# The square of the feed-forward hidden layer taken from PSUM banks in a float32 transformer kernel, 1 core of Trainium2

## The chip, the core and the metric

The kernel runs on one NeuronCore of one Trainium2 chip. The metric is the device time of one execution in microseconds (us). The profile names the engines PE (TensorE; PEld is its weight load), DVE (VectorE), ACT (ScalarE), POOL (GpSimd) and SP (SyncE, which issues the loads). SBUF is the on-chip memory that all engines reach, PSUM the accumulator memory of eight banks of 128 x 512 float32.

## What is computed

Two mixer blocks are applied to 256 tokens of width 1024, and a gated feed-forward layer ends the second one:

```python
def squared_relu_mlp(h, w1, w2):
    return jnp.square(jax.nn.relu(h @ w1)) @ w2
...
        h = modulate(rms_norm(x, norm2_g[l]), sh2, sc2)
        x = x + g2[:, None, :] * squared_relu_mlp(h, w_ff1[l], w_ff2[l])
    return rms_norm(x, norm_f_g)
```

The hidden width is 4096. Everything is float32. The change lies in `jnp.square(jax.nn.relu(h @ w1))`.

## The kernel before, in words

Values lie feature by feature: 128 features on the partitions, 256 tokens along the free dimension. TensorE works on operands in the form fp32r. To keep float32 precision each operand is split in two: a high part (the value rounded to fp32r) and a low part (the value less its high part). A product is then three matmuls: high by high, low weight by high value, high weight by low value.

**Weights** come from HBM in units of 128 x 2048. For each unit SP loads a raw slot; ScalarE writes its high part to a `w_hi` slot (`passing`, L1367, one instruction); GpSimd writes the low part over the raw values (`low`, L641, four instructions of 128 x 512 each, both inputs in SBUF). There are six raw slots and five high slots at this stage, and a slot is filled again only when TensorE has done the product that read it. TensorE waits (`weight`) for two of the four GpSimd quarters of a unit before it starts on it, and for all four at its middle (`second_half`). The names `w_hi_a`, `w_hi_b`, `w_lo_a`, `w_lo_b`, `probT` and `arena` in the rows are further slots of the same kind.

**The first feed-forward product** has 16 groups `f1_0` to `f1_15` of 256 hidden features, one weight unit and 48 matmuls each, into one of three PSUM banks `proj`. The first two are made around a norm and lie elsewhere; from the third on (i = 2 to 15) they are plain. For each group ScalarE takes the relu out of the bank into `tmp` (SBUF) and frees the bank, then writes the square's high part to `hid_hi`; VectorE squares `tmp` in place (L2363) and writes the square less its high part to `hid_lo` (L2365). All of `tmp`, `hid_hi` and `hid_lo` are in SBUF. ScalarE's queue holds, for each group in this order: the high part of a weight unit some groups ahead, the relu, the square.

**The second product** has 8 groups `f2_0` to `f2_7` of 128 output features; each contracts over all 4096 hidden features, from two units (`f2_0a`, `f2_0b`) and with 96 matmuls. In `features` the calls of `weight` for both units stand ahead of the group's first matmul, so `f2_0` starts when two quarters of `f2_0b` are done. Within it the hidden groups are read in order, so the last one (`f1_15`'s) is wanted by the 90th of the 96 matmuls.

Order on every engine is the order in the program. Engines meet at counting semaphores only. The two PSUM banks `scores` (`sc[0]`, `sc[1]`) are not used any more once `f1_0` and `f1_1` have been read from them.

Of the kernel before, what the change touches and what calls it, by code (L numbers as in the profile page):

```python
# [5 lines left out]
F32 = mybir.dt.float32  # L6
F32R = mybir.dt.float32r
ALU = mybir.AluOpType
ACT = mybir.ActivationFunctionType
# [297 lines left out]
def mixer_kernel(nc, a, out):  # L307
    ctx = ExitStack()
    with ctx:
        sems = {}  # L310

        def sem(name):
            if name not in sems:
                sems[name] = ctx.enter_context(nc.semaphore(name))
            return sems[name]

        def sb(name, shape, dt=F32):
            return ctx.enter_context(nc.sbuf_tensor(name, shape, dt))

        def over(name, under, at, shape):  # L320

            return nc.alloc_sbuf_tensor_at(name, shape, F32R, offset=nc.lookup_mloc(under).addr + 4 * at)
# [4 lines left out]
        def fl(ap):  # L327
            return ap.rearrange("p k t -> p (k t)")
# [27 lines left out]
        tmp = sb("tmp", [P, 2, 512])  # L356
# [69 lines left out]
        hid_hi = over("hid_hi", arena, 0, [P, 32, S])  # L426
        hid_lo = over("hid_lo", arena, 8192, [P, 32, S])
# [39 lines left out]
        sc = [ctx.enter_context(nc.psum_tensor(f"scores{i}", [P, 512], F32)) for i in range(2)]  # L467
# [30 lines left out]
        def bank(name):  # L498
            return pp[BANK_OF[name]]
# [4 lines left out]
        def pair_shift(i, j):  # L504

            return stat[:, i, 16 + j:17 + j]
# [5 lines left out]
        def evacuated(name):  # L512

            return bank_free[BANK_OF[name]], USES[name] + 1

        def free_of(name):
            return bank_free[BANK_OF[name]]
# [830 lines left out]
        def _(act):  # L1348
# [22 lines left out]
            def ready(name, ahead=True):  # L1371
                if ahead:
                    passing(name)
                act.wait_ge(proj_ready, GROUP_AT[name] + 1)
                return bank(name)

            def copy_out(name, dst, fn=ACT.Copy, scale=1.0):
                b = ready(name)
                nc.scalar.activation(dst, b[:], fn, scale=scale).then_inc(free_of(name), 1)  # L1379
# [80 lines left out]
            two = lambda t, i: fl(t[:, 2 * i:2 * i + 2])  # L1460
# [268 lines left out]
            for i in range(16):  # L1729
                if i < 2:  # L1730
                    passing(f"f1_{i}")
                    for j in range(2):
                        act.wait_ge(sem("pair_scaled"), 4 + 2 * i + j + 1)
                        r = tmp[:, i, S * j:S * j + S]
                        nc.scalar.activation(r, r, ACT.Relu, bias=pair_shift(i, j)).then_inc(sem("pair_shifted"), 1)
                    act.wait_ge(sem("pair_shifted"), 4 + 2 * i + 2)
                else:
                    act.wait_ge(sem("hid_ready"), i - 1)
                    copy_out(f"f1_{i}", tmp[:, i % 2], fn=ACT.Relu)
                    act.wait_ge(*evacuated(f"f1_{i}"))  # L1740
                nc.scalar.activation(two(hid_hi, i), tmp[:, i % 2], ACT.Square).then_inc(sem("hid_high"), 1)  # L1741
            for i in range(8):
                passing(f"f2_{i}")
                stream_squares(i, i + 1, f"f2_{i}")
# [11 lines left out]
        def _(dve):  # L1756
            own = Steps(dve, "dve_step")
            V = nc.vector

            def ready(name):  # L1760
                dve.wait_ge(proj_ready, GROUP_AT[name] + 1)
                return bank(name)
# [221 lines left out]
            two = lambda t, i: fl(t[:, 2 * i:2 * i + 2])  # L1984
# [209 lines left out]
            for v, pos in enumerate(("c_pos_k", "c_pos_v")):  # L2194
                for g in range(2):
                    src = pairs[:, v, g, :]
# [137 lines left out]
            for name in BRANCHES:  # L2334
                i = int(name[2])
# [22 lines left out]
                gained_low("x3", gain2, i, f"wo2_{i}")  # L2358
            stream_norm("x3", gain2[:], shift=24, pair=lambda i: tmp[:, i])
            for i in range(16):  # L2360
                r = tmp[:, i % 2]
                dve.wait_ge(sem("hid_high"), i + 1)
                own.did(V.tensor_tensor(r, r, r, ALU.mult))  # L2363
                own.settle()
                V.tensor_tensor(two(hid_lo, i), r, two(hid_hi, i).bitcast(F32), ALU.subtract).then_inc(sem("hid_ready"), 1)  # L2365
            for k in range(KD):
                gated(xT[:, k, :], ready(f"f2_{k}")[:, 0:S], k, 40).then_inc(free_of(f"f2_{k}"), 1)
                if k % 2:
# [117 lines left out]
```

## Time and profile before

| | |
|---|---|
| time, median of 3 runs | 920.67 us (920.03 to 921.87) |
| time of the profiled execution | 918.58 us |
| its span (first to last instruction) | 916.8 us |
| TensorE busy | 888.8 us, 97% |
| GpSimd busy | 620.4 us, 68% |
| VectorE, ScalarE busy | 429.2 us (47%), 444.1 us (48%) |
| mean granted TensorE clock | 0.994 of full speed |

All times of day in the text are microseconds from the start of the span. The first feed-forward product runs from about 731 to 810.6, the second from 814 to 908. Busy time counts an engine as busy while an instruction is in it, whether it moves or is held up inside. The difference between the profiled execution's time and its span (1.8 us) lies before the first and behind the last instruction.

### The profile page before, as it was taken

To read this page: it belongs to the slowest core of one execution; us is meant where nothing else is said; L and a number is where in the kernel's file an instruction comes from. 1 tells how busy PE (TensorE), PEld (TensorE's weight loads), DVE (VectorE), ACT (ScalarE), POOL (GpSimd) and SP (SyncE) were. 2 spreads that over 40 slices of the span, in tenths; PEclk is the share of its full clock that TensorE was granted. 3 is DMA by queue.
4 is the path that set the end of the run, shared out by engine and by line. 5 is a ranking of instruction groups with operands and counts; after the bars stand their busy time and mean duration, and the time that the engine had idled before them with its cause. 6 is when DMAs were issued, how large, how long until landed. Compare 5 with 4: busy or idle time off the path is not lost.

```text
span 916.8 us, 16544 instructions
## 1 busy us (share of the span) xinstructions
PE 888.8 (97%) x6840; PEld 828.4 (90%) x6840; DVE 429.2 (47%) x901; ACT 444.1 (48%) x654; POOL 620.4 (68%) x485
## 2 busy tenths in 40 slices
PE   6999999999998999999999999999999999989997
PEld 5898888998777999878988899999999999989996
DVE  3998665203875476873464223231134674531001
ACT  3434664444656453344345447676426675523330
POOL 0766466850000669889776777768889899999880
PEclk9999999999999999999999999999999999999999
DMA  9844548861420279587666435445536555535421
GB/s 346 339 152 162 206 170 329 297 233 39 167 93 1 92 296 395 215 348 274 229 229 206 164 139 178 144 143 185 192 137 266 192 187 188 193 115 184 184 92 46
DMA packets 27906, 177.60 MB, mean 194 GB/s; under 512 B 3080, under 2 KB 5780, under 8 KB 7480
## 3 DMA queue, kind: packets, MB, share of 16 engines
q1 hardware_dynamic: 26248, 174.35, 52.3%
q10 hardware_dynamic: 1584, 2.20, 0.7%
q8 instruction: 54, 0.88, 0.4%
q14 instruction: 20, 0.16, 0.0%
HBM read 174.95 MB, written 3.43 MB: 195 GB/s over the span
## 4 chain that ended last, share of the span: by engine, by line
PE 78%; POOL 9%; DVE 5%; ACT 3%; DMA 2%; issue 2%; ACTq 0%; DVEq 0%; SPq 0%
PE proj L727 15%; PE proj L729 15%; PE proj L730 15%; POOL w_lo L641 7%; PE proj L702 5%; PE proj L763 3%; PE proj L1003 3%; PE proj L810 2%; PE proj L811 2%; PE proj L808 2%; DMA raw<-in_weights 2%; POOL w_lo_b L641 1%; POOL w_lo_a L641 1%; PE mixed L955 1%; PE proj L1078 1%
## 5 line engine op out<-in xcount | busy, mean ns | idle before, releaser
L641 POOL TENSOR_TENSOR w_lo<-raw,w_hi 128x512 fp32r<-128x512 f32 (+2 forms) x336 | 429.3, 1313 | 217.7 <-ACT w_hi L1367 217.7
L729 PE MATMUL proj<-parts,w_lo 128*128 128x256 f32 x952 | 266.3, 280 | 0.6 <-POOL w_lo L641 0.6
L727 PE MATMUL proj<-parts,w_hi 128*128 128x256 f32 x904 | 257.2, 285 | 0.2 <-ACT arena L1392 0.2
L730 PE MATMUL proj<-parts,w_hi 128*128 128x256 f32 x904 | 252.5, 279 | 0.0
L1367 ACT ACTIVATE w_hi<-raw 128x2048 fp32r<-128x2048 f32 (+2 forms) x84 | 158.9, 1894 | 115.3 <-DMA raw<-in_weights 62.1
L729 PEld LDWEIGHTS proj<-parts,w_lo 128*128 128x128 f32 x952 | 179.1, 188 | 1.6 <-POOL w_lo L641 0.8
L727 PEld LDWEIGHTS proj<-parts,w_hi 128*128 128x128 f32 x904 | 169.9, 188 | 2.3 <-issue 1.6
L730 PEld LDWEIGHTS proj<-parts,w_hi 128*128 128x128 f32 x904 | 170.3, 188 | 0.0
L641 POOL TENSOR_TENSOR w_lo<-arena,w_hi 128x512 fp32r<-128x512 f32 x36 | 48.8, 1391 | 43.2 <-ACT w_hi L1367 43.1
L727 PE MATMUL proj<-hid_hi,w_hi 128*128 128x256 f32 x160 | 46.2, 288 | 3.5 <-POOL w_lo L641 3.5
L729 PE MATMUL proj<-hid_hi,w_lo 128*128 128x256 f32 x160 | 45.7, 285 | 0.0
L730 PE MATMUL proj<-hid_lo,w_hi 128*128 128x256 f32 x160 | 45.6, 285 | 0.0
L1379 ACT ACTIVATE arena<-proj 128x512 f32<-128x512 f32 x32 | 18.9, 596 | 54.3 <-PE proj L730 37.5
L808 PE MATMUL proj<-w_hi,parts 128*128 128x512 f32 x112 | 45.1, 402 | 0.0
L810 PE MATMUL proj<-w_lo,parts 128*128 128x512 f32 x112 | 44.4, 396 | 0.6 <-POOL w_lo L641 0.6
L811 PE MATMUL proj<-w_hi,parts 128*128 128x512 f32 x112 | 44.3, 395 | 0.0
L2350 DVE SCALAR_TENSOR_TENSOR xT<-proj,mod,xT 128x256 f32<-128x256 f32 x8 | 3.9, 484 | 85.8 <-PE proj L730 85.8
L1419 ACT ACTIVATE wide<-xT 128x512 f32<-128x512 f32 (+1 forms) x16 | 8.0, 520 | 68.8 <-DVE xT L2350 59.8
L641 POOL TENSOR_TENSOR w_lo<-raw,w_hi_a 128x512 fp32r<-128x512 f32 x28 | 37.7, 1378 | 4.0 <-ACT w_hi_a L1367 4.0
L2363 DVE TENSOR_TENSOR tmp<-tmp 128x512 f32<-128x512 f32 x16 | 20.8, 1302 | 32.1 <-ACT hid_hi L1741 32.1
L763 PE MATMUL proj<-parts,w_hi 128*128 128x256 f32 x192 | 35.2, 283 | 0.5 <-DVE parts L2031 0.4
L727 PEld LDWEIGHTS proj<-hid_hi,w_hi 128*128 128x128 f32 x160 | 30.8, 192 | 3.6 <-issue 3.6
(385 smaller groups left out, 2111.8 us busy)
## 6 DMA issues: line engine op xcount, KB each, us to landing
raw<-in_weights SPq DMA_DIRECT2D x104, 1024.0 KB, 5.1
arena<-in_weights SPq DMA_DIRECT2D x35, 1024.0 KB, 6.3
wide<-in_weights SPq DMA_DIRECT2D x9, 1024.0 KB, 6.8
probT<-in_weights SPq DMA_DIRECT2D x8, 1024.0 KB, 5.2
dil_lines<-dil_line SPq DMA_DIRECT2D x1, 2304.0 KB, 14.2
raw<-in_weights SPq DMA_DIRECT2D x3, 512.0 KB, 6.1
dil_bias<-dil_lines SPq DMA_DIRECT2D x1, 1536.0 KB, 9.9
xT<-in_x SPq DMA_DIRECT2D x2, 512.0 KB, 5.8
```

What stands on the lines that cost most here:

```text
L641: nc.gpsimd.tensor_tensor(lo_slots[RAW_AT[n]][:, at], raw_slots[RAW_AT[n]][:, at], hi_slots[HI_AT[m]][:, at].bitcast(F32), ALU.subtract).t ...
L702: last = nc.tensor.matmul(b[:, S * j:S * j + S], w[:, k, P * j:P * j + P], src[:, k, :], start=first, stop=done and (k == ks[-1] if not wa ...
L727: nc.tensor.matmul(dst, whi, h, start=first, stop=False)
L729: nc.tensor.matmul(dst, wlo, h, start=False, stop=False)
L730: last = nc.tensor.matmul(dst, whi, lo[:, k, :], start=False, stop=stop)
L763: last = nc.tensor.matmul(pair["banks"][i][:, S * j:S * j + S], w[low][:, k, P * j:P * j + P], parts[:, part, k, :], start=fresh, stop=fin ...
L808: nc.tensor.matmul(banks[t], parts[:, 0, kk, at], whi[:, k, :], start=kk == 0, stop=False)
L810: nc.tensor.matmul(banks[t], parts[:, 0, kk, at], wlo[:, k, :], start=False, stop=False)
L811: last = nc.tensor.matmul(banks[t], parts[:, 1, kk, at], whi[:, k, :], start=False, stop=kk == KD - 1)
L1003: last = nc.tensor.matmul(dst, w[:, k, c:c + P], src[:, k, :], start=k == 0, stop=k == KD - 1)
L1367: nc.scalar.activation(hi_slots[HI_AT[m]][:, 0:kt * w], raw_slots[RAW_AT[n]][:, 0:kt * w], ACT.Copy) \
L2363: own.did(V.tensor_tensor(r, r, r, ALU.mult))
```

## The change

For the groups i = 2 to 15, VectorE now makes the square itself: it reads the product's PSUM bank again, takes the maximum with 0 and multiplies by `tmp` (the relu), and writes the square to the PSUM bank `scores`. It frees the product's bank, which the relu did before. ScalarE's second instruction is now a copy of that square (Copy in place of Square, from `scores` in place of `tmp`), and VectorE's subtraction reads `scores` in place of `tmp`. There is a new semaphore `hid_relu`: VectorE waits for the relu, ScalarE for VectorE's square. The groups 0 and 1 are as before. No instruction is added or taken away on any engine.

```diff
                     act.wait_ge(sem("hid_ready"), i - 1)
-                    copy_out(f"f1_{i}", tmp[:, i % 2], fn=ACT.Relu)
+                    nc.scalar.activation(tmp[:, i % 2], ready(f"f1_{i}")[:], ACT.Relu).then_inc(sem("hid_relu"), 1)
                     act.wait_ge(*evacuated(f"f1_{i}"))
-                nc.scalar.activation(two(hid_hi, i), tmp[:, i % 2], ACT.Square).then_inc(sem("hid_high"), 1)
+                src = tmp[:, i] if i < 2 else sc[i % 2][:]
+                nc.scalar.activation(two(hid_hi, i), src, ACT.Square if i < 2 else ACT.Copy).then_inc(sem("hid_high"), 1)
...
             for i in range(16):
-                r = tmp[:, i % 2]
-                dve.wait_ge(sem("hid_high"), i + 1)
-                own.did(V.tensor_tensor(r, r, r, ALU.mult))
-                own.settle()
-                V.tensor_tensor(two(hid_lo, i), r, two(hid_hi, i).bitcast(F32), ALU.subtract).then_inc(sem("hid_ready"), 1)
+                r, name = tmp[:, i % 2], f"f1_{i}"
+                if i < 2:
+                    square = r
+                    dve.wait_ge(sem("hid_high"), i + 1)
+                    own.did(V.tensor_tensor(r, r, r, ALU.mult))
+                    own.settle()
+                else:
+                    square = sc[i % 2][:]
+                    dve.wait_ge(sem("hid_relu"), i - 1)
+                    V.scalar_tensor_tensor(square, bank(name)[:], 0.0, r, ALU.max, ALU.mult).then_inc(free_of(name), 1)
+                    dve.wait_ge(sem("hid_high"), i + 1)
+                V.tensor_tensor(two(hid_lo, i), square, two(hid_hi, i).bitcast(F32), ALU.subtract).then_inc(sem("hid_ready"), 1)
```

VectorE's queue at the groups i = 1, 2 and 3, before and then changed, with the semaphore that each row waits for:

```order
L2363 TENSOR_TENSOR tmp<-tmp 128x512 [waits hid_high]
L2365 TENSOR_TENSOR hid_lo<-tmp,hid_hi 128x512 [waits dve_step]
L2363 TENSOR_TENSOR tmp<-tmp 128x512 [waits hid_high]
L2365 TENSOR_TENSOR hid_lo<-tmp,hid_hi 128x512 [waits dve_step]
L2363 TENSOR_TENSOR tmp<-tmp 128x512 [waits hid_high]
L2365 TENSOR_TENSOR hid_lo<-tmp,hid_hi 128x512 [waits dve_step]
```

```order
L2366 TENSOR_TENSOR tmp<-tmp 128x512 [waits hid_high]
L2373 TENSOR_TENSOR hid_lo<-tmp,hid_hi 128x512 [waits dve_step]
L2371 SCALAR_TENSOR_TENSOR scores<-proj,tmp 128x512 [waits hid_relu]
L2373 TENSOR_TENSOR hid_lo<-scores,hid_hi 128x512 [waits hid_high]
L2371 SCALAR_TENSOR_TENSOR scores<-proj,tmp 128x512 [waits hid_relu]
L2373 TENSOR_TENSOR hid_lo<-scores,hid_hi 128x512 [waits hid_high]
```

From the third group on, VectorE's square stands ahead of ScalarE's high part instead of behind it, and neither VectorE instruction has two inputs in SBUF any more. ScalarE's queue at i = 3 and 4, before and then changed (the `w_hi` rows are high parts of weight units ahead; `bank_free` counts the bank's releases):

```order
L1367 ACTIVATE w_hi<-probT 128x2048 [waits raw_in4,proj_ready,hid_ready]
L1379 ACTIVATE tmp<-proj 128x512 [waits proj_ready]
L1741 ACTIVATE hid_hi<-tmp 128x512 [waits bank_free2]
L1367 ACTIVATE w_hi<-raw 128x2048 [waits raw_in3,proj_ready,hid_ready]
L1379 ACTIVATE tmp<-proj 128x512 [waits proj_ready]
L1741 ACTIVATE hid_hi<-tmp 128x512 [waits bank_free1]
```

```order
L1367 ACTIVATE w_hi<-probT 128x2048 [waits raw_in4,proj_ready,hid_ready]
L1739 ACTIVATE tmp<-proj 128x512 [waits proj_ready]
L1742 ACTIVATE hid_hi<-scores 128x512 [waits bank_free2]
L1367 ACTIVATE w_hi<-raw 128x2048 [waits raw_in3,proj_ready,hid_ready]
L1739 ACTIVATE tmp<-proj 128x512 [waits proj_ready]
L1742 ACTIVATE hid_hi<-scores 128x512 [waits bank_free1]
```

The rows keep their places. The release that `hid_hi` waits for came from ScalarE's own relu and now comes from VectorE, and the next `w_hi` row is queued behind it.

## Rows read from the trace of the kernel before

**Rows 1.** The page: busy per engine, and the chain's shares.

```profile
PE 888.8 (97%) x6840; PEld 828.4 (90%) x6840; DVE 429.2 (47%) x901; ACT 444.1 (48%) x654; POOL 620.4 (68%) x485
...
PE 78%; POOL 9%; DVE 5%; ACT 3%; DMA 2%; issue 2%; ACTq 0%; DVEq 0%; SPq 0%
```

**Rows 2.** Waits, 735 to 816: who for whom, us in total, times, longest.

```profile
DVE tmp L2363 <- ACT hid_hi L1741: 32.1, 15, 3.3
...
PE proj L727 <- POOL w_lo L641: 3.5, 1, 3.5
POOL w_lo L641 <- ACT w_hi_b L1367: 0.7, 1, 0.7
```

**Rows 3.** TensorE in order of time: start, length, [idle before].

```profile
810.32 0.28 PE L730 MATMUL proj<-parts,w_hi_b 128*128 128x256 f32 x1
814.06 0.55 PE L727 MATMUL proj<-hid_hi,w_hi 128*128 128x256 f32 x1 [3.46 <-POOL w_lo L641]
```

**Rows 4.** The chain that ended last, 757 to 815: start, length, what.

```profile
757.18 23.70 POOL w_lo L641 x16
...
793.13 20.68 POOL w_lo L641 x14
814.06 0.55 PE proj L727
```

**Rows 5.** GpSimd in order of time; a weight unit is x4.

```profile
744.38 6.41 POOL L641 TENSOR_TENSOR w_lo_b<-arena,w_hi 128x512 fp32r<-128x512 f32 x4
...
810.86 5.86 POOL L641 TENSOR_TENSOR w_lo<-raw,w_hi 128x512 fp32r<-128x512 f32 x4
816.69 5.02 POOL L641 TENSOR_TENSOR w_lo_b<-arena,w_hi 128x512 fp32r<-128x512 f32 x4
```

**Rows 6.** GpSimd and VectorE groups, 658.1 to 674: form, count | busy, mean ns.

```profile
L641 POOL TENSOR_TENSOR w_lo<-raw,w_hi 128x512 fp32r<-128x512 f32 x12 | 15.0, 1302 | 3.4 <-ACT w_hi L1367 3.4
...
L2341 DVE TENSOR_TENSOR arena<-proj,arena 128x512 f32<-128x512 f32 x3 | 2.1, 692 | 14.9 <-PE proj L730 14.9
```

**Rows 7.** The same two engines, 687.2 to 692.2.

```profile
L641 POOL TENSOR_TENSOR w_lo<-raw,w_hi 128x512 fp32r<-128x512 f32 x3 | 5.2, 1743 | 0.0
...
L2031 DVE TENSOR_TENSOR parts<-arena,parts 128x512 fp32r<-128x512 f32 x3 | 5.2, 1781 | 0.0
```

**Rows 8.** VectorE groups of the whole run, by form.

```profile
L2365 DVE TENSOR_TENSOR hid_lo<-tmp,hid_hi 128x512 fp32r<-128x512 f32 x16 | 25.7, 1609 | 0.5
...
L2363 DVE TENSOR_TENSOR tmp<-tmp 128x512 f32<-128x512 f32 x16 | 20.8, 1302 | 32.1 <-ACT hid_hi L1741 32.1
L2257 DVE SCALAR_TENSOR_TENSOR scores<-arena,sq,scores 128x512 f32<-128x512 f32 x25 | 16.9, 751 | 1.1 <-DMA arena<-in_weights 1.1
```

**Rows 9.** Four stretches: busy (instructions), granted clock, DMA share, GB/s.

```profile
core 0: us, PE busy (x) PEld busy (x) DVE busy (x) ACT busy (x) POOL busy (x), PEclk, DMA share, GB/s
658.10:674.00 15.90, 15.90 (x137) 15.90 (x137) 1.67 (x3) 5.76 (x3) 15.90 (x13) 1.00 0.33 127
742.50:810.60 68.10, 68.10 (x578) 67.89 (x576) 38.41 (x26) 37.59 (x37) 68.10 (x46) 1.00 0.54 186
813.90:817.30 3.40, 3.24 (x15) 3.27 (x16) 0.46 (x1) 0.00 (x0) 3.40 (x3) 0.50 0.24 101
817.40:820.80 3.40, 3.40 (x30) 3.40 (x30) 0.00 (x0) 0.00 (x0) 3.40 (x4) 1.00 0.00 0
```

**Rows 10.** VectorE's first op behind each second product.

```profile
827.27 0.48 DVE L2350 SCALAR_TENSOR_TENSOR xT<-proj,mod,xT 128x256 f32<-128x256 f32 x1 [12.91 <-PE proj L730]
838.69 0.48 DVE L2350 SCALAR_TENSOR_TENSOR xT<-proj,mod,xT 128x256 f32<-128x256 f32 x1 [10.94 <-PE proj L730]
```

**Rows 11.** ScalarE in order of time, one unit.

```profile
793.64 0.60 ACT L1379 ACTIVATE tmp<-proj 128x512 f32<-128x512 f32 x1 [2.63 <-PE proj L730]
794.27 0.63 ACT L1741 ACTIVATE hid_hi<-tmp 128x512 fp32r<-128x512 f32 x1
794.80 1.90 ACT L1367 ACTIVATE w_hi<-raw 128x2048 fp32r<-128x2048 f32 x1
```

## The prediction

> **What bounds the kernel now.** I read the page first. TensorE is busy 97% of the span and holds 78% of the chain that ended last; the next engine in it is GpSimd with 9% [rows 1]. So TensorE bounds nearly everywhere, and a change away from it can only give back what TensorE waits for. I then read the waits of the stage that the diff touches, 735 to 816. VectorE waits for ScalarE's high part 32.1 us in 15 waits, but that is idle time of an engine with time to spare. TensorE has one wait in the whole stage: 3.5 us for GpSimd's low part [rows 2]. TensorE in order of time shows the place: the last matmul of `f1_15` starts at 810.32 and the first of `f2_0` at 814.06, idle 3.46 us before it, released by L641 [rows 3]. The chain of waits tells how this delay came about: it runs over GpSimd's low parts without a break (16 instructions from 757.18, 14 from 793.13) and comes to TensorE only at 814.06 [rows 4]. All through this stage GpSimd is the engine that is late, and TensorE lives on the lead that it had at the start, until `f2_0` asks for two units at once.
>
> How late, the timeline of GpSimd tells. The unit that starts at 744.38 is `f1_6`'s, the one at 810.86 is `f2_0b`'s; between them lie 11 units (`f1_6` to `f1_15`, and `f2_0a`), so one takes (810.86 - 744.38) / 11 = 6.04 us. The unit at 816.69, behind VectorE's last subtraction, takes 5.02 [rows 5]. TensorE's own period is 5.65 us (48 matmuls; 578 of them in 68.1 us is 0.118 each [rows 9]). GpSimd loses 0.4 us on TensorE per unit, and would gain 0.6 if it ran at 5.02.
>
> **Why GpSimd is slow here.** Two stretches of an earlier stage answer it. From 658.1 to 674 three VectorE instructions of 128x512 run with one input from a PSUM bank and one from SBUF (L2341): they take 692 ns, and the twelve GpSimd instructions around them 1302 ns on average [rows 6]. From 687.2 to 692.2 VectorE runs subtractions with both inputs in SBUF (L2031): 1781 ns each, and GpSimd's take 1743 ns [rows 7]. So a VectorE instruction with two SBUF inputs costs the GpSimd instruction beside it 1743 - 1302 = 0.44 us, and one with a PSUM input costs nothing that these rows show. The stage of the change has two of the costly kind per group, L2363 (1302 ns) and L2365 (1609 ns) [rows 8]; 2 x 0.44 = 0.88 of the 1.02 us that a unit is slower.
>
> **The change part by part, i = 2 to 15.**
>
> *VectorE's square* (L2363, two SBUF inputs) becomes one instruction with a PSUM input, an SBUF input and a PSUM output. No row has exactly that at this width beside GpSimd. The nearest are L2341 with 692 ns [rows 6], and L2257, which reads and writes the `scores` banks, with 751 ns [rows 8]. I take 0.75. Below 0.69 nothing points, above I bound it by the slowest two-input row, 1.78 [rows 7]. It lies on no path that sets the end.
>
> *VectorE's subtraction* reads `scores` in place of `tmp`: 0.69 by L2341 [rows 6], at most the 1.6 of now [rows 8].
>
> *GpSimd* then has no costly neighbour. A unit takes 5.02 [rows 5]. From 744.38 it needs 11 x 5.02 + 2.5 (two quarters of `f2_0b`) = 57.7 us, so it could release `f2_0` at 802.1. TensorE wants it at 810.32 + 0.12 = 810.44. The lead is 8.3 us. The groups 0 and 1 keep their two-SBUF instructions; these run before about 742 and lie outside the count. It is enough that a unit falls to (810.44 - 2.5 - 744.38) / 11 = 5.78 us, that is, that 0.26 of the 1.02 us goes. Even if one of the two VectorE instructions went on blocking, 5.02 + 0.51 = 5.53 would do. So this gain has a ceiling, and it is reached with room.
>
> *ScalarE* has to wait for VectorE's square between relu and copy. Behind its copy the `w_hi` high part is queued, and GpSimd waits for that. Now the relu, the square and the high part take from 793.64 to 796.70, after 2.63 us idle [rows 11]. The wait adds 0.75 plus two hand-offs of some 0.05, and the copy costs the 0.60 of the relu in place of 0.63. So the high part of `f2_0b` ends at about 797.5 in place of 796.7, and GpSimd, which must not start before, would have two quarters at 800.0: still 10 us ahead of 810.44. ScalarE's work per group rises from 3.1 to 3.9 us, inside a period of 5.65.
>
> *The product's bank* is freed by VectorE: relu 0.6 and square 0.75 after the product ends, 1.4 us in place of 0.6. With three banks it is wanted again two products later, 11.3 us. Cost nothing; it would begin to cost with VectorE some 10 us late.
>
> *`hid_lo` of group 15* comes earlier if anything; `f2_0` wants it at its 90th matmul, 10 us after its start.
>
> **The sum.** First term, the wait: `f2_0` starts at 810.44 in place of 814.06, 3.62 us. Second term, the clock. Behind the idle stretch the rows show the granted TensorE clock at 0.50, the 1.2 GHz level: 15 matmuls between 813.9 and 817.3, against 30 in the next 3.4 us at 1.00 (2.4 GHz) [rows 9]. From its first matmul at 814.06 to VectorE's first instruction behind it at 827.27, `f2_0` takes 13.21 us; the next product takes 838.69 - 827.27 = 11.42 [rows 10]. Of the 1.79 us between them about 0.2 is the tail from the last matmul to VectorE (a matmul lasts 0.28 us and the next starts after 0.12 [rows 3, 9]), which is in the first number only; 1.6 us is the clock's. Before the idle stretch, with TensorE busy, the clock is 1.00 [rows 9], so without the stretch I expect no fall. Together 3.62 + 1.6 = 5.2 us. Behind `f2_0` all is paced by TensorE: loads, high and low parts of the later units wait for products to end, and move with them. No third term.
>
> The span of 916.8 becomes 911.6, and the profiled execution's own 918.58 becomes 913.4. The three runs' median is 920.67, 2.1 us over the profiled execution; the difference has no row, so I take the 5.2 off the median: 915.5 us.
>
> **The rivals.**
> - *The clock falls anyway* (5%): the wait is gone, but `f2_0` still has a half-speed stretch. Then 920.67 - 3.6 = 917.1. Against it: 1.00 all through 742.5 to 810.6 [rows 9].
> - *The change doesn't do what it says* (7%): the new VectorE instructions hold GpSimd up as the old ones do, because the multiply with a PSUM output is another form than L2341. Then a unit stays at 6.0 and the wait stays: 920 to 921. The rows for it would be a GpSimd instruction of 1.74 us beside L2371; against it stand the 1302 ns beside L2341 [rows 6], which is the very form of the subtraction, and that alone would do.
> - *Slower* (5%): TensorE writes PSUM while VectorE now reads one bank and writes another, and would be held up meanwhile. If it stood still for all of the new instruction, 14 x 0.75 = 10.5 us are lost and 5.2 won: 926.0. It decides from 5.2 / 14 = 0.37 us per group. Against it: between 658.1 and 674, with VectorE and ScalarE reading PSUM banks, TensorE did 137 matmuls in 15.9 us, 8.6 per us, as between 742.5 and 810.6 (8.5) [rows 9].
>
> The Trainium skill, page "SBUF — State Buffer", section "SBUF: two separate sides", says that VectorE and GpSimd share one port pair, and that a VectorE instruction takes it, whole and exclusively, when it has two SBUF inputs and GpSimd reads SBUF. By that rule it is the number of SBUF inputs that counts and not the operation, so the second rival is wrong and the wait goes; rows 6 and 7 agree for TENSOR_TENSOR, and no row shows it for the new operation. The Trainium skill, page "PSUM — Partial Sum Buffer", section "PSUM bank collisions raise a hardware error", says that the hardware does not stall two engines at PSUM; by it the third rival's 10.5 us would be 0, and the trace's matmul rate agrees.
>
> **How the numbers follow.** The forecast as summed has 83%. Its own range is 914.0 to 917.0: the runs before spread from 0.6 below to 1.2 above their median, and the clock's term could be 1.3 to 1.8. With part of the first rival the range is 913.8 to 918.2. 0.2% is 1.8 us, about what a measurement of this kernel can tell from no change. Faster by more: the forecast but for a stray median, and the first rival, 0.87. Within: the second rival, 0.08. Slower: 0.05.
>
> **What would show it.** Right: in the profile after, TensorE has no wait for L641 at the border, GpSimd's units from 744 on take 5.0 us with waits for `w_hi` between them, the granted clock is 1.00 from 731 to the end of the second product, L2371 takes about 750 and L2373 about 690 ns, and `f2_0` is as long as `f2_1`. Wrong: GpSimd instructions of 1.7 us beside L2371 or L2373; a TensorE idle row at the border for another reason; fewer than 8.4 matmuls per us in the first product.

## The result, and the profile after

| | before | after |
|---|---|---|
| time, median of 21 executions each | 918.47 us (916.46 to 921.87) | 913.58 us (911.34 to 923.03) |
| ratio, 95% interval | | 0.9948 (0.9929 to 0.9967) |
| profiled execution, its span | 918.58, 916.8 us | 914.18, 912.4 us |

The change makes the kernel 4.9 us faster by the medians, 4.8 by the ratio. The forecast was 5.2 us less, which is a ratio of 0.9944. The forecast time of 915.5 is 1.9 us too high. The measured one lies 0.4 us under the forecast's own range (914.0 to 917.0) and 0.2 us under the wider one with a part of the first rival (913.8 to 918.2). The 5.2 had been taken off 920.67, a median of three executions, and the kernel before has 918.47 over 21.

The page of the kernel after, the rows that answer to [rows 1]:

```profile
PE 886.5 (97%) x6840; PEld 826.9 (91%) x6840; DVE 405.8 (44%) x901; ACT 443.4 (49%) x654; POOL 608.0 (67%) x485
...
PE 88%; DVE 4%; ACT 3%; DMA 2%; issue 1%; POOL 1%; ACTq 0%; DVEq 0%; SPq 0%
```

GpSimd has left the chain: 9% of it became 1%, and TensorE's share rose from 78 to 88%. VectorE has lost 23.4 us of busy time with the same 901 instructions. The waits from 731 to 816 (who for whom: us in total, times, longest):

```profile
DVE scores L2371 <- ACT tmp L1739: 43.0, 13, 3.6
ACT tmp L1739 <- PE proj L730: 20.8, 11, 1.9
ACT hid_hi L1742 <- DVE scores L2371: 11.0, 14, 1.0
DVE hid_lo L2373 <- ACT hid_hi L1742: 9.3, 14, 0.7
```

TensorE's wait of [rows 2] is not in the list any more. The new waits are short ones between ScalarE and VectorE, and nobody waits for them at the end. TensorE in order of time (start, length) at the border of the two products:

```profile
811.18 0.28 PE L730 MATMUL proj<-parts,w_hi_b 128*128 128x256 f32 x1
811.30 0.28 PE L727 MATMUL proj<-hid_hi,w_hi 128*128 128x256 f32 x1
```

`f2_0` now follows at the pitch of 0.12 us; in [rows 3] it followed after 3.74. GpSimd in order of time, a unit is x4, idle time before it in brackets:

```profile
744.87 5.06 POOL L641 TENSOR_TENSOR w_lo_b<-arena,w_hi 128x512 fp32r<-128x512 f32 x4
...
795.01 10.05 POOL L641 TENSOR_TENSOR w_lo<-raw,w_hi 128x512 fp32r<-128x512 f32 x8
805.03 5.02 POOL L641 TENSOR_TENSOR w_lo_b<-arena,w_hi 128x512 fp32r<-128x512 f32 x4
810.02 5.04 POOL L641 TENSOR_TENSOR w_lo_a<-probT,w_hi_a 128x512 fp32r<-128x512 f32 x4
815.34 5.05 POOL L641 TENSOR_TENSOR w_lo<-raw,w_hi_b 128x512 fp32r<-128x512 f32 x4 [0.29 <-ACT w_hi_b L1367]
826.23 5.05 POOL L641 TENSOR_TENSOR w_lo<-raw,w_hi 128x512 fp32r<-128x512 f32 x4 [5.84 <-ACT w_hi L1367]
```

The twelfth unit from 744.87 on, which is `f2_0b`'s, begins at 800.0 (the second half of the row at 795.01) in place of 810.86 in [rows 5]: 11 units in 55.2 us, 5.02 each. Its first two quarters are done 8.8 us before TensorE asks. By 826 GpSimd is so far ahead that it waits 5.84 us for a high part. VectorE's and ScalarE's instructions of a group, first VectorE's two by form (count | busy, mean ns | idle before) in 731 to 816, then ScalarE in order of time:

```profile
L2371 DVE SCALAR_TENSOR_TENSOR scores<-proj,tmp 128x512 f32<-128x512 f32 x14 | 9.8, 698 | 43.0 <-ACT tmp L1739 43.0
L2373 DVE TENSOR_TENSOR hid_lo<-scores,hid_hi 128x512 fp32r<-128x512 f32 x14 | 9.7, 692 | 9.3 <-ACT hid_hi L1742 9.3
```
```profile
794.50 0.60 ACT L1739 ACTIVATE tmp<-proj 128x512 f32<-128x512 f32 x1 [1.93 <-PE proj L730]
795.87 0.60 ACT L1742 ACTIVATE hid_hi<-scores 128x512 fp32r<-128x512 f32 x1 [0.77 <-DVE scores L2371]
796.36 1.91 ACT L1367 ACTIVATE w_hi<-raw 128x2048 fp32r<-128x2048 f32 x1
```

The hand-over from ScalarE to VectorE and back costs 0.77 us of ScalarE's time, and it comes out of the 2.63 us that ScalarE was idle before [rows 11]. The granted clock in three stretches (busy and count of PE, PEld, DVE, ACT, POOL; then clock, DMA share, GB/s), and VectorE's first instruction behind the first two of the second products:

```profile
742.50:810.60 68.10, 68.10 (x580) 68.10 (x579) 18.00 (x26) 38.34 (x38) 68.10 (x55) 1.00 0.54 186
811.30:814.70 3.40, 3.40 (x31) 3.40 (x30) 1.39 (x2) 2.44 (x3) 3.40 (x3) 1.00 0.63 195
814.80:818.20 3.40, 3.40 (x31) 3.40 (x30) 0.00 (x0) 0.46 (x1) 3.11 (x4) 1.00 0.24 99
```
```profile
823.01 0.48 DVE L2351 SCALAR_TENSOR_TENSOR xT<-proj,mod,xT 128x256 f32<-128x256 f32 x1 [8.82 <-PE proj L730]
834.27 0.48 DVE L2351 SCALAR_TENSOR_TENSOR xT<-proj,mod,xT 128x256 f32<-128x256 f32 x1 [10.78 <-PE proj L730]
```

The stretches behind the border are at 1.00 with 31 matmuls in 3.4 us, where [rows 9] had 0.50 and 15. `f2_0` takes 823.01 - 811.30 = 11.71 us, against 13.21 before [rows 10].

The spans differ by 916.8 - 912.4 = 4.4 us, but the last matmul of `f1_15` starts at 811.18 here and at 810.32 in [rows 3]: 0.86 us was lost before that point. From there on the kernel after is 4.4 + 0.86 = 5.26 us shorter.

### The profile page after: what moved, and what is told of

Read it like the earlier page. It is cut to its first block, busy times and chain, and to the rows that moved or that the text cites. A ratio compares the mean times of both kernels' runs of the same rounds, so it can differ in the third digit from the quotient of the medians.

```text
span 912.4 us, 16544 instructions
## 1 busy us (share of the span) xinstructions
PE 886.5 (97%) x6840; PEld 826.9 (91%) x6840; DVE 405.8 (44%) x901; ACT 443.4 (49%) x654; POOL 608.0 (67%) x485
## 4 chain that ended last, share of the span: by engine, by line
PE 88%; DVE 4%; ACT 3%; DMA 2%; issue 1%; POOL 1%; ACTq 0%; DVEq 0%; SPq 0%
PE proj L727 18%; PE proj L729 18%; PE proj L730 18%; PE proj L702 5%; PE proj L763 3%; PE proj L1003 2%; PE proj L810 2%; PE proj L811 2%; PE proj L808 2%; DMA raw<-in_weights 2%; PE mixed L955 1%; POOL w_lo L641 1%; PE proj L1078 1%; PE transposed L926 1%; PE mixed L938 1%
## 5 line engine op out<-in xcount | busy, mean ns | idle before, releaser
L727 PEld LDWEIGHTS proj<-parts,w_hi 128*128 128x128 f32 x904 | 169.9, 188 | 2.9 <-issue 2.1
L730 PEld LDWEIGHTS proj<-parts,w_hi 128*128 128x128 f32 x904 | 170.3, 188 | 0.0
L763 PEld LDWEIGHTS proj<-parts,w_hi 128*128 128x128 f32 x192 | 29.8, 188 | 2.5 <-issue 2.5
L730 PEld LDWEIGHTS proj<-hid_lo,w_hi 128*128 128x128 f32 x160 | 30.2, 189 | 0.0
```

The source lines that it names most:

```text
L727: nc.tensor.matmul(dst, whi, h, start=first, stop=False)
L730: last = nc.tensor.matmul(dst, whi, lo[:, k, :], start=False, stop=stop)
L763: last = nc.tensor.matmul(pair["banks"][i][:, S * j:S * j + S], w[low][:, k, P * j:P * j + P], parts[:, part, k, :], start=fresh, stop=fin ...
```

## The experiments

**The border wait, removed in another way.** If the gain is the border wait and nothing else, the kernel before, with each group of the second product waiting for its second unit only when it comes to read it, should gain the same.

```diff
-            def weight(u):
+            def weight(u, wait=True):
...
-                pe.wait_ge(lo_ready, 4 * m + 2)
+                if wait:
+                    pe.wait_ge(lo_ready, 4 * m + 2)
...
-                        whi, wlo = weight(u)
+                        whi, wlo = weight(u, name[:2] != "f2")
...
+                    if name[:2] == "f2" and in_unit == 0:
+                        pe.wait_ge(lo_ready, 4 * SPLIT_AT[u] + 2)
```

> The kernel before, with one edit: a group of the second product waits for its second weight unit when it comes to it, not ahead of its first matmul. VectorE's work is untouched. Border theory (the only thing that the change could give back is TensorE's wait ahead of f2_0, with the clock's fall behind it): GpSimd's units stay at 6.0 us from 744 to 810, but TensorE has no idle stretch at the border, because f2_0b's first two quarters (done at about 813.8) are wanted only 5.65 us after 810.4; about 5.2 us faster than before, as much as the change. Rival (the gain of the change comes from the shorter VectorE and ScalarE work itself): no wait of VectorE or ScalarE is shortened here, so the time is that of before within 1 us.

Measured: 922.7 us against 920.15 for the kernel before on the same chip, ratio 1.0014 (0.9995 to 1.0034). No gain. The trace has the border matmuls in step (TensorE, then VectorE and GpSimd in order of time, then the waits from 814 to 880):

```profile
811.20 0.28 PE L733 MATMUL proj<-parts,w_hi_b 128*128 128x256 f32 x1
811.32 0.28 PE L730 MATMUL proj<-hid_hi,w_hi 128*128 128x256 f32 x1
```
```profile
835.26 17.49 DVE L2139 TENSOR_TENSOR wide<-wide 128x256 f32<-128x256 f32 x1 [0.48 <-ACT wide L1422]
```
```profile
847.52 4.94 POOL L641 TENSOR_TENSOR w_lo_b<-arena,w_hi_a 128x512 fp32r<-128x512 f32 x4
855.87 1.28 POOL L641 TENSOR_TENSOR w_lo_a<-probT,w_hi_b 128x512 fp32r<-128x512 f32 x1 [3.40 <-ACT w_hi_b L1370]
```
```profile
PE sums L842 <- DVE wide L2139: 7.1, 1, 7.1
```

So the border wait went, and one of 7.1 us took its place 41 us later. VectorE's addition of two squares for the last norm (L2139, two inputs in SBUF, of 128x256; before, at L2136, it took 2.37 us there) stood 17.49 us in the engine. GpSimd ran without a pause meanwhile; the addition ended at 852.75, behind the start of GpSimd's first pause at 852.46. TensorE's column sum needed it and waited. The granted clock fell to half speed during the wait and stayed there for about 4.4 us behind its end (0.50 from 852.8 to 856.2, 0.85 over the next 3.4 us).

That gives a second edit: the same addition with one of its inputs in a PSUM bank, so that it doesn't have two in SBUF.

```diff
-                stream_squares(i, i + 1, f"f2_{i}")
+                stream_squares(i, i + 1, f"f2_{i}", (sc[0], sc[1], pt)[i // 2][:, 0:S] if i % 2 and i < KD - 1 else None)
...
+                    if name == "xf":
+                        b = (sc[0], sc[1], pt)[i][:, 0:S]
                     V.tensor_tensor(a, a, b, ALU.add).then_inc(sem("sq_folded"), 1)
```

The kernel before with this edit alone, with both edits, and unchanged, and the kernel after with this edit alone:

> The kernel before, with the second product's three folds of squares (VectorE, 128x256, two SBUF inputs) taking one input from a PSUM bank: ScalarE writes the squares 1, 3 and 5 there. Everything else as before. Starved-fold theory (in part of the executions of before GpSimd, late from the first product, runs without a break when the first fold is due, and VectorE, and behind it TensorE's column sums, wait until it pauses): the runs above 920 us become rare; the profile keeps the border wait of 3.5 us and the half-speed stretch; median 917 to 918.5, still 4 to 5.5 us over the changed kernel. Rival (the spread of before has nothing to do with the fold): the same median and spread as before.

> Both edits on the kernel before: the second weight unit is waited for when it is come to, and the folds take one input from PSUM. VectorE's work in the first product is untouched, with two SBUF inputs, and GpSimd stays at 6.0 us per unit. Border theory: no wait of TensorE at the border or at the fold, the time of the changed kernel within 1.5 us. Rival (there is more in the change than the border wait and what follows it): some us over the changed kernel.

> The kernel before once more, for another profiled execution. Starved-fold theory: an execution over 920 us shows VectorE's first fold (128x256) in flight for much longer than the 2.4 us of the first profile and a wait of TensorE's column sums; one of 917 to 918 us does not. Rival: the slower executions differ by half-speed stretches alone.

> The changed kernel with the folds from PSUM. In its profile GpSimd pauses for 1.2 us beside the first fold, so the fold waits little: no difference to the changed kernel within 1 us in the median; fewer runs above 916 us if the starved fold makes those.

Measured, against 919.37 us for the kernel before on the same chip:

| kernel | median | ratio (95%) |
|---|---|---|
| before, the addition from PSUM | 919.12 us | 1.0003 (0.9977 to 1.0029) |
| before, the later wait and the addition from PSUM | 913.8 us | 0.9944 (0.9931 to 0.9958) |
| before, unchanged | 919.43 us | 1.0011 (0.9993 to 1.0028) |
| after, the addition from PSUM | 911.76 us | 0.9934 (0.9915 to 0.9952) |

The second row is the result of the change without a single touch on the square. In its trace (VectorE behind `f2_1`; GpSimd, 742.5 to 810.6 by form and in order of time):

```profile
833.92 0.48 DVE L2356 SCALAR_TENSOR_TENSOR xT<-proj,mod,xT 128x256 f32<-128x256 f32 x1 [10.78 <-PE proj L733]
834.86 0.42 DVE L2142 TENSOR_TENSOR wide<-wide,scores 128x256 f32<-128x256 f32 x1 [0.46 <-ACT scores L1423]
```
```profile
L641 POOL TENSOR_TENSOR w_lo<-raw,w_hi 128x512 fp32r<-128x512 f32 x12 | 17.8, 1512 | 0.0
```
```profile
787.73 5.92 POOL L641 TENSOR_TENSOR w_lo_a<-probT,w_hi 128x512 fp32r<-128x512 f32 x4
```

GpSimd is as slow as before, the addition takes 0.42 us in place of 17.49, and no wait of TensorE for GpSimd or for the addition is left. From the start of `f1_15`'s last matmul (810.84) to the end of the program's last one (906.64) this kernel takes 95.80 us, as the kernel after does, and the kernel before 101.08. So the border wait, with what follows it on the clock, is shown to be the whole gain, and what a slow GpSimd costs depends on where somebody first waits for it. The first row of the table says that the addition's 2.4 us in the kernel before cost nothing that can be measured, and its executions spread as widely (916.28 to 928.2), which speaks against the idea that a held-up addition makes the kernel before spread.

**One part alone.** The prediction says that even one of the two costly VectorE instructions removed would do (5.53 us per unit). First the subtraction alone, the square still from two SBUF inputs but written to the bank (an edit of the kernel before); then the square alone, from its bank but written to `tmp` (an edit of the kernel after):

```diff
+                square = r if i < 2 else sc[i % 2][:]
                 dve.wait_ge(sem("hid_high"), i + 1)
-                own.did(V.tensor_tensor(r, r, r, ALU.mult))
+                own.did(V.tensor_tensor(square, r, r, ALU.mult))
...
-                V.tensor_tensor(two(hid_lo, i), r, two(hid_hi, i).bitcast(F32), ALU.subtract).then_inc(sem("hid_ready"), 1)
+                V.tensor_tensor(two(hid_lo, i), square, two(hid_hi, i).bitcast(F32), ALU.subtract).then_inc(sem("hid_ready"), 1)
```

> Half of the change: from the third group on VectorE's multiply still has two inputs in SBUF but writes to the PSUM bank, and the subtraction reads it there; ScalarE still squares the relu and frees the bank. Port theory (each VectorE instruction with two SBUF inputs costs GpSimd about 0.44 us, one with a PSUM input nothing): GpSimd's units fall to about 5.5 us, under TensorE's 5.65, so the border wait is gone all the same and the time is that of the full change, 5.2 us under before, within 1. If the gain went in proportion to the contention removed, it would be half, 2.6 us.

```diff
-                src = tmp[:, i] if i < 2 else sc[i % 2][:]
+                src = tmp[:, i % 2]
...
-                    square = sc[i % 2][:]
+                    square = r
```

> The other half of the change: VectorE makes the square from the bank and frees it, as in the change, but writes it to SBUF; ScalarE copies it and VectorE subtracts from there, with two SBUF inputs. Port theory: GpSimd's units at about 5.5 us, no border wait, the time of the change within 1 us. Proportional gain: half, 2.6 us under before.

Measured: the subtraction alone 912.44 us, ratio 0.9911 (0.9884 to 0.9937); the square alone 914.5 us, ratio 0.9908 (0.9886 to 0.993). That is 7.7 and 9.1 us under the kernels before beside them, more than the 5.2 within 1 that was expected; the times themselves are within 1.2 us of the change's 913.58, and it is the kernel before that stood high there, at 920.15 and 923.55. Neither trace has a border wait, and in both the stage from `f1_15`'s last matmul to the program's last takes 95.80 us. First the kernel with the subtraction alone, then the other, VectorE by form and a GpSimd unit:

```profile
L2364 DVE TENSOR_TENSOR scores<-tmp 128x512 f32<-128x512 f32 x13 | 16.9, 1304 | 38.1 <-ACT hid_hi L1741 38.1
L2366 DVE TENSOR_TENSOR hid_lo<-scores,hid_hi 128x512 fp32r<-128x512 f32 x13 | 9.0, 691 | 0.4
```
```profile
755.23 5.49 POOL L641 TENSOR_TENSOR w_lo<-raw,w_hi 128x512 fp32r<-128x512 f32 x4
```
```profile
L2373 DVE TENSOR_TENSOR hid_lo<-tmp,hid_hi 128x512 fp32r<-128x512 f32 x14 | 18.3, 1307 | 9.1 <-ACT hid_hi L1742 9.1
L2371 DVE SCALAR_TENSOR_TENSOR tmp<-proj,tmp 128x512 f32<-128x512 f32 x13 | 9.0, 691 | 32.7 <-ACT tmp L1739 32.7
```
```profile
756.37 5.49 POOL L641 TENSOR_TENSOR w_lo<-raw,w_hi 128x512 fp32r<-128x512 f32 x4
```

In either, units start 5.44 to 5.51 us apart, 5.47 on average, against 5.02 in the kernel after: one two-SBUF instruction per group costs 0.45 us per unit, whichever of the two it is and wherever it writes. It also settles what the prediction's 2 x 0.44 = 0.88 left open of the 1.02 us. The 11 units from 744.38 to 810.86 in [rows 5] last 66.5 us, 11.3 more than 11 of 5.02, and 24 two-SBUF instructions of VectorE start in them: 0.47 each. The prediction took two per unit, but a unit that is slower than TensorE's period of 5.65 meets more than two.

**Is it the SBUF inputs, or VectorE's time?** The changed kernel, with two VectorE multiplies more per group (their result is not used): once `tmp` by `tmp`, once the idle other `scores` bank by `tmp`.

```diff
+                    for _ in range(2):
+                        dve.wait_ge(*evacuated(name))
+                        own.settle()
+                        own.did(V.tensor_tensor(r, r, r, ALU.mult))
```

> The change, with two more VectorE multiplies per group from the third on, both inputs in SBUF, results not used. Port theory: GpSimd's units are at 5.02 + 2 x 0.44 = 5.9 to 6.0 us again, the border wait is back (3 to 4 us) with a half-speed stretch behind it: the time of before within 1.5 us. Rival (the new order of square and high part, or the new place of the bank's release, brings the gain): the time of the change, as these two are kept.

```diff
+                        own.did(V.tensor_tensor(r, sc[(i + 1) % 2][:], r, ALU.mult))
```

> As the kernel with two more multiplies per group, but these read one input from an idle PSUM bank. VectorE does the same number of instructions of the same size. Port theory: GpSimd's units stay at 5.0 us, no border wait, the time of the change within 1 us. Rival (VectorE's sheer amount of work or its later hand-over makes the difference): the time of the kernel with two SBUF multiplies more, some 5 us over the change.

Measured: with two SBUF inputs 922.13 us, ratio to the kernel before 1.0021 (0.9999 to 1.0042); with one from PSUM 913.72 us, ratio 0.9926 (0.9898 to 0.9954). VectorE by form and TensorE's waits in the first, VectorE by form in the second:

```profile
L2375 DVE TENSOR_TENSOR tmp<-tmp 128x512 f32<-128x512 f32 x26 | 38.3, 1472 | 1.8
```
```profile
PE proj L727 <- POOL w_lo L641: 3.5, 1, 3.5
```
```profile
L2375 DVE TENSOR_TENSOR tmp<-scores,tmp 128x512 f32<-128x512 f32 x26 | 18.0, 692 | 1.8
```

The same number of instructions, operation, size and place: with two SBUF inputs GpSimd's unit is back at 5.95 to 6.40 and the whole gain is gone; with one from PSUM the unit stays at 5.05 to 5.09 and nothing is lost. The Trainium skill says in "SBUF — State Buffer", section "SBUF: two separate sides", that VectorE takes the port pair that it shares with GpSimd when both of its inputs come from SBUF and GpSimd reads SBUF. These runs agree: the multiply and the subtraction slow GpSimd with two SBUF inputs and don't with one from PSUM. SCALAR_TENSOR_TENSOR was run here in its PSUM form alone, which doesn't. The price, 0.47 us for each such instruction, is less than the 0.69 us of the shortest L2363 in the kernel before.

**What a wait at the border costs.** The changed kernel with a wait put back: `f2_0` starts behind the last `hid_lo`, or behind the last relu; and the changed kernel unchanged beside them.

```diff
-                wait = (lambda k: pe.wait_ge(sem("hid_ready"), k // 2 + 1)) if i == 0 else None
+                wait = (lambda k: pe.wait_ge(sem("hid_ready"), 16)) if i == 0 else None
```

> The change, with f2_0's first matmul made to wait for the last hidden group's low part. That is done at 814.2 in the changed kernel's profile, f2_0 began at 811.3: an idle stretch of 2.8 us at the border with no delay of GpSimd. Clock theory (an idle stretch of this length is followed by a stretch at 1.2 GHz that costs TensorE about 1.6 us more than the idle time): a granted clock of 0.50 behind it, and 4.4 us over the change. Rival (the fall at the border was no consequence of the idle time): clock 1.00, 2.8 us over the change.

```diff
+                if i == 0:
+                    pe.wait_ge(sem("hid_relu"), 14)
```

> The change, with f2_0's first matmul made to wait for the relu of the last hidden group: an idle stretch of about 0.8 us at the border. Both clock theories: 0.8 us over the change, if a stretch this short leaves the clock at 1.00, as the 1.3 and 1.6 us stretches early in the trace of before did; 2.4 us over it if the clock falls.

> The changed kernel itself, beside the others on one chip: 4.4 to 5.6 us under before, the base from which the runs with a longer idle stretch are read.

Measured: long 917.31 us, short 913.21, none 912.76. The long one's first matmul of `f2_0` and two stretches behind it, then the short one's and the stretch right behind it:

```profile
814.08 0.36 PE L727 MATMUL proj<-hid_hi,w_hi 128*128 128x256 f32 x1 [2.87 <-DVE hid_lo L2373]
```
```profile
815.00:818.40 3.40, 3.40 (x19) 3.40 (x18) 0.00 (x0) 0.01 (x1) 3.32 (x3) 0.50 0.12 51
818.50:821.90 3.40, 3.40 (x31) 3.40 (x30) 0.00 (x0) 0.00 (x0) 1.60 (x2) 1.00 0.02 5
```
```profile
808.73 0.38 PE L727 MATMUL proj<-hid_hi,w_hi 128*128 128x256 f32 x1 [0.69 <-ACT tmp L1741]
```
```profile
808.70:812.10 3.40, 3.38 (x28) 3.38 (x29) 1.39 (x2) 2.40 (x2) 3.10 (x4) 1.00 0.87 299
```

Idle for 2.87 us, TensorE was granted 0.50 (1.2 GHz) behind it and the median rose by 4.55 us, 1.7 more than the wait. Its trace agrees: from the first matmul of the second product to the start of its last one it takes 94.17 us, where the kernel after takes 92.49. Idle for 0.69 us, it stayed at 1.00; the median rose by 0.45, and in the trace `f2_0` starts 0.85 us late and the second product is 0.27 us longer. These medians are of 4 to 6 executions, so their tenths are inside the scatter. In all six traces with an idle stretch of 2.87 to 3.64 us at the border (four kernels) the clock fell to 0.50 there, and in none of the twelve others. So the second term of the sum is caused by the first, and the two together are priced right.

On that chip the kernel before had a median of 923.55 us (12 executions), and the change gained 10.8 us: ratio 0.9879 (0.9859 to 0.99) for the unchanged copy, 0.9933 for the long wait. This is twice the forecast, and led to the last question.

**How large is the gain, and what is the base?** The two kernels, and the two other fast ones, side by side on a further chip:

> The kernel before, unchanged. By the theory of the drawn clock its executions line up by mean granted clock: near 918 us at 0.996 and 994, about 921 to 923 at 0.991, about 925 at 0.987, and ratio to the kernel before 1.000 within 0.002. By the rival, that a chip has a base of its own, executions at the same clock differ from these values by 2 us or more, all in one direction.

> The changed kernel, unchanged, on the same chip. By the sum of the prediction it is 5.2 us under the kernel before at an equal number of early half-speed stretches: 911.5 to 913 us at a clock of 0.996 to 0.998, 914.5 at 0.994. By the rival of a chip's own base the difference stays near 5 but both values are shifted together.

> The changed kernel with the folds of squares taking one input from PSUM. If the fold is off the path there, the time equals that of g2 within 1 us; if it gives what an earlier run of it suggested, it is about 1 us under g2.

> The kernel before with the subtraction alone taken from PSUM. Half of the change already removes the border wait, so the time equals that of g2 within 1 us. If the other half is worth something of its own (fewer two-SBUF instructions late in the stage), it is 1 us or more above g2.

| kernel | median | ratio (95%) |
|---|---|---|
| before (the runs beside) | 918.85 us (23) | |
| before, unchanged | 919.22 us (12) | 0.9993 (0.9975 to 1.0012) |
| after, unchanged | 912.93 us (6) | 0.992 (0.9893 to 0.9946) |
| after, the addition from PSUM | 913.69 us (6) | 0.9923 (0.9896 to 0.9951) |
| before, the subtraction from PSUM alone | 913.89 us (12) | 0.9942 (0.9918 to 0.9966) |

The gain is 5.9 us here. The kernel after with the addition from PSUM, 1.0 us under the change's 912.76 on the chip before, is 0.8 above the change here; over both it has 912.1 (12 executions), the change 913.21 (31), the subtraction alone 913.0 (18), all inside each other's spread. Nothing that was tried beats the change by a measurable amount; half of it does as well.

The traces tell where the executions of one kernel part. In early stages there are stretches of 3.4 us at half speed at three places, near 153, 216 and 277 us, each in some executions only and at most two in one trace. The first matmul of `f2_0`, the stretch at 216.5 and the last four matmuls of the program in two of them, the kernel before here (none early), then the change here (one at 216.5):

```profile
813.04 0.36 PE L727 MATMUL proj<-hid_hi,w_hi 128*128 128x256 f32 x1 [3.44 <-POOL w_lo L641]
```
```profile
216.50:219.90 3.40, 3.40 (x25) 2.89 (x23) 2.36 (x8) 0.68 (x3) 0.00 (x0) 1.00 0.01 2
```
```profile
909.70 1.22 PE L847 MATMUL sums<-cols,rstd 128*128 128x128 f32 x4 [0.57 <-DVE rstd L1799]
```
```profile
809.79 0.28 PE L727 MATMUL proj<-hid_hi,w_hi 128*128 128x256 f32 x1
```
```profile
216.50:219.90 3.40, 3.40 (x10) 2.69 (x9) 1.68 (x5) 0.00 (x0) 0.00 (x0) 0.50 0.01 2
```
```profile
904.76 0.71 PE L847 MATMUL sums<-cols,rstd 128*128 128x128 f32 x4 [0.57 <-DVE rstd L1800]
```

Worked out from the traces of the profiled executions: the start of the last matmul of `f1_15`, the wait from there to the first of `f2_0` less the pitch of 0.12, the second product from the start of its first matmul to the start of its last, and the rest to the end of the program's last matmul.

| kernel | early half-speed stretches | last of `f1_15` | wait | second product | rest | time |
|---|---|---|---|---|---|---|
| before, last chip | none | 809.32 | 3.60 | 94.18 | 3.70 | 918.10 |
| before, first trace | 216 | 810.32 | 3.62 | 94.16 | 3.18 | 918.58 |
| before, with the runs on the addition | 216 | 809.62 | 3.80 | 94.06 | 3.19 | 917.96 |
| after, last chip | 216 | 809.67 | 0 | 92.49 | 3.19 | 912.66 |
| after, first trace | 277 | 811.18 | 0 | 92.49 | 3.19 | 914.18 |
| after, with the border waits | 216, 277 | 811.47 | 0 | 92.50 | 3.19 | 914.43 |
| after, the addition from PSUM | none | 808.69 | 0 | 92.50 | 3.70 | 912.20 |

The wait and the second product together are 5.27 to 5.37 us shorter in the change than in the kernel before. The rest is 3.2 or 3.7 us in this table: towards the end of every trace the granted clock falls to 0.50, and in some it falls before the last four matmuls, which then take 1.22 us in place of 0.71. That happens with a border wait and without one (the last row), so it is no part of the gain. Up to the first product all 18 traced kernels are the same, and their last matmul of `f1_15` starts at 807.8 to 809.3 without an early stretch (5 traces), at 809.4 to 810.3 with the one at 216 alone (5), at about 810.9 with the one at 153 alone (2), and at 810.7 to 812.3 with the one at 277, alone or with that at 216 (6).

Executions without a trace can only be sorted by their mean granted clock (104 of before, 31 of after), and that is too coarse to test the sum. One stretch more lowers the mean by about 3.4 x 0.5 / 916 = 0.0019, and before has the border's one more than after. Medians at that distance are 917.2 at 0.996 against 911.9 at 0.998, 918.05 at 0.994 against 913.0 at 0.996, and 919.1 at 0.993 against 912.9 at 0.995: 5.1 to 6.2 us. But 0.995 (7 executions of before) against 0.997 (3 of after) gives 8.1, and the two traced executions of before with no early stretch and with one both have 0.994.

## Why the prediction was right, and where it failed

**The bound** (TensorE, and GpSimd late for it at one place): right. The wait of [rows 2] and [rows 4] was the only thing in the stage that the change could give back, and it gave back that, with the clock's fall behind it, and no more.

**Why GpSimd was slow** (0.44 us per VectorE instruction with two SBUF inputs, from [rows 6] and [rows 7]; 0.47 measured): right, and shown, by adding such instructions (gain gone) and by adding the same with one PSUM input (nothing lost).

**GpSimd's unit at 5.02, lead of 8.3 us**: 5.02 and 8.8. **One instruction alone would do, at 5.53**: either one alone gave 5.47 and no border wait.

**GpSimd would wait for `w_hi` between its units**, one of the signs named: it did not until 815.34. The high parts come early enough to keep it running at 5.02 all through the stage; that it catches up with ScalarE so soon was wrong, and costs or gains nothing.

**VectorE's new instructions**, taken at 0.75 and 0.69: 0.698 and 0.692. **ScalarE's detour** of 0.75 plus two hand-offs: 0.77 idle, hidden. **The bank** held longer: TensorE did 580 matmuls in 68.1 us, 578 before [rows 9].

**First term, 3.62 us**: 3.74 - 0.12 = 3.62. **Second term, 1.6 us**: the second product takes 94.16 us in [rows 3]'s trace and 92.49 in the trace after, 1.67; of it 1.50 lies in `f2_0` and 0.16 in `f2_1`. The other two traces of before give 1.57 and 1.69. Together 5.29 where 5.2 was forecast.

**The rivals.** The clock doesn't fall without the wait. The change does what it says. TensorE isn't held up by VectorE's PSUM traffic: the matmul rate is unchanged, and 28 PSUM-reading VectorE instructions more cost nothing (580 matmuls in 68.1 us there too). The place where a slow GpSimd would be felt next was no rival, and the first experiment showed it to be one for another way of removing the wait: there my forecast of a gain fell, with a new wait of 7.1 us.

**The step that failed** is the last one, the base: "the difference has no row, so I take the 5.2 off the median". The term was put at 920.67 us and measured 918.47. The three executions that made 920.67 had drawn high. Later sets of runs gave the same kernel 918.47 (21), 920.15 (23), 919.37 (22), 919.43 (12), 918.85 (23) and 919.22 (12), and once 923.55 (12); over all 125 executions the median is 919.37, and of draws of three from them 16 in 100 have a median of 920.67 or more. The profiled execution's own time, 918.58, from which the prediction had worked out 913.4 us before it set that aside, was the better base: 913.58 was measured. That it fits to 0.2 us is luck in part, since 918.58 is one execution of a kernel whose sets have medians from 918.47 to 920.15, and once 923.55. And the range took the base's error from the spread of three executions, "0.6 below to 1.2 above", where 125 span 916.3 to 927.4. That the mechanism fixes the difference to some tenths says nothing of the absolute time to better than the base's 2 us.

**Open.** Why the kernel before stood at 923.55 in the set of runs with the border waits: the same chip gave 919.37 in a later set, so it is no property of the chip. Its executions there lay mostly at a clock of 0.990 to 0.991, but also about 3 us over others at that clock. None of them was traced. Also open is why the change, which by the traces is worth 5.3 to 5.4 us, gained 4.9, 10.8 and 5.9 us in three sets of runs; the medians' own scatter covers the first and the last. And what makes an execution draw an early half-speed stretch isn't shown: TensorE waits 1.58 us just before 277 in the first trace of before and in that of after alike, and the clock fell behind it in the second alone.

## What to carry to other kernels

When GpSimd is late, look at what VectorE runs beside it: each VectorE instruction with both inputs in SBUF cost a GpSimd instruction of 1.30 us another 0.44 to 0.47, and one input from a PSUM bank that happens to be free made that zero. Before you remove a wait by letting the waiting engine go on, look who is next to meet the late engine; here making the late engine faster removed the wait for good, and letting TensorE go ahead moved it to a place where it was 7.1 us long. And take the base of a forecast from a traced execution whose half-speed stretches you know, or widen the range by the spread of the base; a median of three was off by more than the tenths that the mechanism left open.

## What the runs showed of the hardware that was not expected

A VectorE instruction with two SBUF inputs can be kept waiting past many GpSimd instructions: the addition of 128x256 for the last norm took 17.49 us in the first experiment, while GpSimd ran thirteen instructions without a pause. Its time is set by GpSimd's next pause. The first such addition in the kernel before and GpSimd's next row, then the same in the kernel after:

```profile
839.66 2.37 DVE L2136 TENSOR_TENSOR wide<-wide 128x256 f32<-128x256 f32 x1 [0.48 <-ACT wide L1419]
```
```profile
841.91 5.05 POOL L641 TENSOR_TENSOR w_lo<-raw,w_hi 128x512 fp32r<-128x512 f32 x4 [0.17 <-ACT w_hi L1367]
```
```profile
835.24 1.32 DVE L2137 TENSOR_TENSOR wide<-wide 128x256 f32<-128x256 f32 x1 [0.48 <-ACT wide L1419]
```
```profile
837.49 5.04 POOL L641 TENSOR_TENSOR w_lo<-raw,w_hi 128x512 fp32r<-128x512 f32 x4 [1.22 <-ACT w_hi L1367]
```

GpSimd's pauses begin at 841.91 - 0.17 = 841.74 and 837.49 - 1.22 = 836.27, and the additions end at 842.03 and 836.56, 0.29 us later in both, as in the first experiment (852.46 and 852.75). With one input from PSUM the addition took 0.42 us in the middle of GpSimd's run. In the stage of the first product VectorE's two-SBUF instructions of 128x512 got in between GpSimd's, which made no pause from 744.38 to 841.74: none of the 32 of the kernel before took more than 1.81 us. What decides between the two isn't shown.

The multiply with one input from PSUM and its output in PSUM took 698 ns for 512 columns in the kernel after, and 691 with its output in SBUF in the kernel with the square alone; the output's place makes next to no difference.
